# Attention and memory heads of two hybrid layers: one list of units at fixed distances

## The chip, the core and the metric

The kernel runs on one core of a Trainium2 chip, as one launch. The metric is the device time of that launch in microseconds (us). The engines are PE (matrix products, weights loaded by PEld), DVE (vector work), ACT (activations and copies), POOL and SP (which starts the large loads).

## What is computed

Two layers over 256 context tokens and 256 latent tokens (512 rows, four tiles of 128; tiles 0 and 1 are the context), width 1024, all in fp32. The part that matters here is the mixer of each layer, after its input projections:

```python
# context queries see the 256 context keys, latent queries see all 512
s = einsum('qd,kd->qk', q, k) * scale
p = softmax(s);  o = einsum('qk,kd->qd', p, v)     # 6 grouped-query heads, 4 latent heads, dv 64
# 4 memory heads (width 96), both directions; dmat from cumulated gates, tril-masked
w = exp(dmat - m_t) * einsum('td,sd->ts', q, k)
h = (w @ v) / max(|sum(w)|, exp(-m_t))
```

The second layer needs latent queries alone. Around the mixer stand RMS norms with a modulation computed from a condition vector, an output projection, a dense SwiGLU of width 3584 in the first layer, and in the second eight SwiGLU experts of which each token takes two.

## The kernel before

Every engine runs its own instruction list; semaphores tie them. PSUM has eight banks of 128x512 fp32. `plan_banks` walks the same order as the code and gives every product a bank and a turn in it. A producer waits until the bank's earlier occupant was evacuated (`product`), a consumer until it is full (`take_out`).

The `heads` stage works on units. A unit is one head and one tile of 128 queries: kind "A" is a softmax head (ten of them, h below 6 grouped-query, the others latent), kind "M" a memory head. Tiles 0 and 1 have 256 keys, tiles 2 and 3 have 512. `mixer_units` puts 40 A units and 16 M units into one order in layer 0, 20 and 8 in layer 1, the M units spread evenly among the A units. Each unit goes through

- scores on PE (L956, L959 for A, L963 for M), into bank 0 or 1 for A, bank 3 for M;
- for A: row maximum on DVE (L1873), exponential with row sum on ACT (L1433), into `PA`, two buffers;
- for M: three exponentials of decays on ACT (L1441, L1442, L1444) into `EF` and `EB`, one buffer each, which wait for a masked diagonal from POOL; then on DVE the products with the scores (L1845, L1847), three small operations, and two operations (L1861, L1862) that combine them into `WT`;
- transposes on PE (L974), bank 2 for A, bank 4 for M, and their copy by ACT (L1417) into `PT` or `PTM`, one buffer each;
- values on PE (L989), bank 5 for A, bank 6 for M;
- output on DVE (a reciprocal L1833 and a multiply L1834 for A, a copy L1838 for M).

On PE the step of a unit is: its scores, then the values of the unit two before it of the same kind, then the transposes of the unit before it of the same kind. ACT does the unit's exponential (or decays) and then the copy of the transposes of the previous unit of that kind. DVE does the row maximum (or the products), a pending combine, and the output of the unit two before of the same kind. After the last unit each kind is finished in turn.

Two other works are mixed in. `decay_rows` makes two 512-wide products (L946) for the next memory head in bank 7, each copied by ACT (L1422); it is called once ahead of the loop and at three M units per layer. A modulation step (L819, eight products) or the closing step of one (`turn_modulation`, L830, sixteen products two columns wide) follows some units: ten steps in layer 0, five in layer 1, spread evenly over the units. Their weights come through the same ring of six slots that feeds all other weights, filled by SP in the order of use.

After the heads, `out_project` takes squares of the memory outputs on ACT, normalises on DVE, and transposes (L1034) and multiplies on PE.

## Time and profile before

| | |
|---|---|
| median of 3 runs | 2357.25 us (2354.44 to 2359.21) |
| profiled execution: own time | 2356.24 us |
| its span | 2354.4 us (1.8 us lie around the span) |
| PE, DVE, ACT busy over the span | 2226.9, 1469.2, 1217.0 us |
| heads of layer 0: 248.75 to 418.60 us | 169.85 us |
| heads of layer 1: 1157.20 to 1263.60 us | 106.40 us |

The table is read as one execution's account. A stage's length is taken from the start of its first product (L946) to the start of the first product of the next stage (L1024). "Idle before" in a row is the time an engine stood still ahead of that group, and the arrow names what ended it. The granted clock is a share of TensorE's 2.4 GHz: 0.50 is 1.2 GHz.

### The profile page before, as it was taken

The page shows a single profiled execution, that of the slowest core. Times are in us where ns is not written, and L with a number is a line of the kernel's source. Part 1 is how long each engine was busy: PE and PEld are TensorE (multiplying, and loading weights), DVE is VectorE, ACT ScalarE, POOL GpSimd, SP SyncE. Part 2 cuts the span into 40 slices and gives each one's busy share as a digit, 9 for nine tenths or more (in the row PEclk, how much of TensorE's full clock was granted, in tenths as well). Part 3 has the DMA queues.
Part 4 walks back from the last instruction along what each step waited for, and adds up shares of the span by engine and source line. Part 5 has one row for each costly group of instructions (what it writes and reads, how often), then busy time and mean ns, then how long its engine had stood idle before and what let it go on. Part 6 is the DMA issues. An engine that isn't in the chain of part 4 may idle for free.

```text
span 2354.4 us, 28542 instructions
## 1 busy us (share of the span) xinstructions
PE 2226.9 (95%) x10512; PEld 1756.3 (75%) x10512; DVE 1469.2 (62%) x1666; ACT 1217.0 (52%) x1264; POOL 53.8 (2%) x105
## 2 busy tenths in 40 slices
PE   4998899889999999999898899999999999999997
PEld 2795456768888888797457688888888787878886
DVE  1446444453434333646354688888888888888886
ACT  2342444343223232434254577777777777777774
POOL 4000000000000000000000000000000000000000
PEclk9998788999999999999798899999999999999999
DMA  9225233223232322122441499999999999999994
GB/s 299 70 92 186 83 108 107 72 80 99 89 107 89 106 85 67 30 88 72 175 144 61 153 353 343 356 349 347 358 345 366 324 372 331 362 333 369 334 356 163
DMA packets 247205, 483.87 MB, mean 206 GB/s; under 512 B 8544, under 2 KB 21488, under 8 KB 247008
## 3 DMA queue, kind: packets, MB, share of 16 engines
q1 hardware_dynamic: 245056, 478.84, 57.7%
q0 software_dynamic: 1392, 1.99, 0.3%
q10 hardware_dynamic: 688, 2.15, 0.3%
q8 instruction: 40, 0.66, 0.1%
q14 instruction: 29, 0.24, 0.0%
HBM read 481.90 MB, written 1.05 MB: 205 GB/s over the span
## 4 chain that ended last, share of the span: by engine, by line
PE 84%; DVE 7%; ACT 4%; issue 2%; DMA 2%; SPq 1%; POOL 0%; DVEq 0%; ACTq 0%; POOLq 0%
PE bank L795 23%; PE bank L797 23%; PE bank L796 23%; PE bank L989 2%; PE bank L819 2%; DMA ring<-in_mod_w 2%; PE bank L830 1%; PE bank L1121 1%; PE bank L956 1%; PE bank L974 1%; SPq L674 1%; PE bank L811 1%; PE bank L1149 1%; PE bank L1114 1%; ACT W1H L575 1%
## 5 line engine op out<-in xcount | busy, mean ns | idle before, releaser
L580 DVE TENSOR_TENSOR W2L<-ring,W2H 128x2048 fp32r<-128x2048 f32 x126 | 288.5, 2290 | 119.7 <-ACT W2H L575 119.7
L580 DVE TENSOR_TENSOR W0L<-ring,W0H 128x2048 fp32r<-128x2048 f32 x126 | 288.7, 2292 | 111.4 <-ACT W0H L575 111.4
L580 DVE TENSOR_TENSOR W1L<-ring,W1H 128x2048 fp32r<-128x2048 f32 x126 | 288.4, 2289 | 95.1 <-ACT W1H L575 95.1
L575 ACT ACTIVATE W2H<-ring 128x2048 fp32r<-128x2048 f32 x126 | 241.5, 1917 | 160.4 <-PE bank L797 154.1
L575 ACT ACTIVATE W1H<-ring 128x2048 fp32r<-128x2048 f32 x126 | 241.7, 1918 | 121.8 <-PE bank L797 121.8
L575 ACT ACTIVATE W0H<-ring 128x2048 fp32r<-128x2048 f32 x126 | 241.7, 1918 | 52.4 <-PE bank L797 52.2
L795 PE MATMUL bank<-W1H,TH 128*128 128x512 f32 x560 | 222.3, 397 | 7.4 <-DVE TL L2047 7.4
L795 PE MATMUL bank<-W2H,TH 128*128 128x512 f32 x560 | 225.1, 402 | 0.0
L797 PE MATMUL bank<-W2H,TL 128*128 128x512 f32 x560 | 218.3, 390 | 0.0
L796 PE MATMUL bank<-W2L,TH 128*128 128x512 f32 x560 | 218.2, 390 | 0.0
L797 PE MATMUL bank<-W1H,TL 128*128 128x512 f32 x560 | 218.1, 389 | 0.0
L796 PE MATMUL bank<-W1L,TH 128*128 128x512 f32 x560 | 218.1, 389 | 0.0
L795 PE MATMUL bank<-W0H,TH 128*128 128x512 f32 x448 | 179.1, 400 | 0.5 <-DVE TL L2025 0.5
L797 PE MATMUL bank<-W0H,TL 128*128 128x512 f32 x448 | 174.9, 390 | 0.0
L796 PE MATMUL bank<-W0L,TH 128*128 128x512 f32 x448 | 174.2, 389 | 0.0
L795 PEld LDWEIGHTS bank<-W1H,TH 128*128 128x128 f32 x560 | 105.1, 188 | 32.5 <-DVE W2L L580 8.9
L796 PEld LDWEIGHTS bank<-W2L,TH 128*128 128x128 f32 x560 | 105.1, 188 | 25.1 <-issue 3.8
L795 PEld LDWEIGHTS bank<-W2H,TH 128*128 128x128 f32 x560 | 105.1, 188 | 25.1 <-issue 3.8
L796 PEld LDWEIGHTS bank<-W1L,TH 128*128 128x128 f32 x560 | 105.2, 188 | 22.6 <-issue 1.4
L797 PEld LDWEIGHTS bank<-W2H,TL 128*128 128x128 f32 x560 | 105.1, 188 | 22.0
L797 PEld LDWEIGHTS bank<-W1H,TL 128*128 128x128 f32 x560 | 105.1, 188 | 21.9
L797 PEld LDWEIGHTS bank<-W0H,TL 128*128 128x128 f32 x448 | 84.1, 188 | 18.2
(329 smaller groups left out, 4029.2 us busy)
## 6 DMA issues: line engine op xcount, KB each, us to landing
ring<-in_moe_wg SPq DMA_DIRECT2D x112, 1024.0 KB, 6.8
ring<-in_moe_wu SPq DMA_DIRECT2D x112, 1024.0 KB, 7.1
ring<-in_moe_wd SPq DMA_DIRECT2D x112, 1024.0 KB, 7.0
ring<-in_mod_w SPq DMA_DIRECT2D x48, 1024.0 KB, 7.7
ring<-in_ffn_wg SPq DMA_DIRECT2D x14, 1024.0 KB, 5.0
ring<-in_ffn_wu SPq DMA_DIRECT2D x14, 1024.0 KB, 5.0
ring<-in_ffn_wd SPq DMA_DIRECT2D x14, 1024.0 KB, 5.0
ring<-in_w_in SPq DMA_DIRECT2D x16, 768.0 KB, 4.2
```

Source lines behind the costliest of these rows:

```text
L575: act.activation(hi, raw, ACT.Copy).then_inc(split_hi, 1)
L580: dve.tensor_tensor(lo, raw, hi.bitcast(F32), ALU.subtract).then_inc(split_lo, 1)
L674: sp.dma_start(slot_ap(slot, nk, w), src).then_inc(slot_full[slot], 16)
L795: pe.matmul(o, x[0], w[0], start=start, stop=False)
L796: pe.matmul(o, x[0], w[1], start=False, stop=False)
L797: return pe.matmul(o, x[1], w[0], start=False, stop=stop)
L811: pe.matmul(o[:, :], ident, cst[:, 0:512], start=True, stop=True)
L819: mm = pe.matmul(o[32 * k:32 * k + 32, :], cwide[:, 4 * half + k, :], w[:, k, :], start=half == 0, stop=half == 1)
L830: mm = pe.matmul(o[:, at:at + 2], rows[:, i, k * P:(k + 1) * P], cst[:, C_QUADS:C_END], start=True, stop=True)
L956: mm = pe.matmul(o[:, 0:nk], GT[p, h % 3, rows], GT[p, 3, 0:nk], start=True, stop=True)
L974: mm = pe.transpose(o[:, b * P:(b + 1) * P], src[:, b * P:(b + 1) * P], ident)
L989: mm = pe.matmul(o[:, 0:n], w[:, b * P:(b + 1) * P], v, start=b == 0, stop=b == nb - 1)
```

## The change

All units of a layer stand in one list, `units`, and a unit's place in it fixes everything. At step i, PE does the scores of unit i, the transposes of unit i-2 and the values of unit i-3; ACT does the decay rows if any, the exponential of unit i-1, the copy of the transposes of unit i-2 and the decays of unit i+1; DVE does the row maximum or the products of unit i, the combine of unit i-1 and the output of unit i-4. The kinds no longer have banks of their own: scores rotate over banks 0, 1, 2, transposes over 3, 4, values over 5, 6. `EF` and `EB` become two buffers each; `WT` goes, as the memory weights now use `PA`; `PT` and the former `PTM` alternate by unit.

Two A heads of a tile with 256 keys form one unit: two score products side by side in one bank, one row-maximum instruction with two results, two exponentials of 256, four transposes and one 512-wide copy, the values of both heads in one bank, one reciprocal and one multiply of 128 columns. Layer 0 so has 30 A units and 16 M units, and its ten modulation steps are spread over 46 units in place of 56. Layer 1 keeps 20 and 8.

```diff
+    return unit[1][0] + 1 if first and unit[1][0] + 1 < MH else None
 
-    mem = [("M", h, t) for h in range(MH) for t in memory_tiles(layer)]
+    att = []
+    for t in query_tiles(layer):
+        together = [(0, 1), (4, 5), (2, 6), (3, 7), (8, 9)]
+        att += [("A", hs, t) for hs in (together if t < 2 else [(h,) for h in range(AH + LH)])]
+    mem = [("M", (h,), t) for h in range(MH) for t in memory_tiles(layer)]
     out, share = [], len(mem) / len(att)
     for i, u in enumerate(att):
...
+
+def ranks(layer):
+
+    seen, out = {"A": 0, "M": 0}, []
+    for u in mixer_units(layer):
+        out.append(seen[u[0]])
+        seen[u[0]] += 1
+    return out
+
+
+TURN_AFTER, VALUES_AFTER, OUT_AFTER = 2, 3, 4
 
 
...
-                plan.add(("mod", *quad, i) if i < 4 else ("modT", *quad), 7)
+        units = mixer_units(L)
+        for i in range(len(units) + VALUES_AFTER):
+            if i < len(units):
+                plan.add(("S", L, units[i]), i % 3)
+                if decay_rows_for(L, units[i]):
+                    for d in range(2):
+                        plan.add(("C", L, decay_rows_for(L, units[i]), d), 7)
+            if 0 <= i - TURN_AFTER < len(units):
+                plan.add(("T", L, units[i - TURN_AFTER]), 3 + i % 2)
+            if 0 <= i - VALUES_AFTER:
+                plan.add(("O", L, units[i - VALUES_AFTER]), 5 + i % 2)
+            if i < len(units) and units[i] in steps:
+                quad, k = steps[units[i]]
...
-        PT = view(hT, 2048, 512)
-        EF = view(hT, 2560, 512)
-        EB = view(hT, 3072, 512)
-        WT = view(hT, 3584, 512)
-        PTM = view(mix, 1600, 512)
+        PT = (view(hT, 2048, 512), view(mix, 1600, 512))
+        EF = (view(hT, 2560, 512), view(hT, 3584, 512))
+        EB = (view(hT, 3072, 512), view(mix, 2240, 512))
...
-        nmax, rsum, rinv, warm = tiny(2), tiny(4), tiny(1), tiny(1)
+        nmax, rsum, rinv, warm = tiny(8), tiny(16), tiny(4), tiny(1)
...
+                def scores(i):
+                    kind, hs, t = units[i]
+                    nk, rows = keys(units[i]), slice(t * P, (t + 1) * P)
+                    o, full = product(("S", L, units[i]))
+                    for x, h in enumerate(hs):
+                        to = o[:, x * nk:(x + 1) * nk]
+                        if kind == "M":
+                            mm = pe.matmul(to, QK[0:MD, h, rows], QK[0:MD, 4 + h, 0:nk], start=True, stop=True)
+                        elif h < AH:
...
+                    mm.then_inc(full, 1)
+
+                def turn(i):
+                    if units[i][0] == "A":
+                        evacuated(pe, ("S", L, units[i]))
                     else:
-                        pe.wait_ge(sem(f"weights_ready{L}"), n + 1)
-                    o, full = product(("T", L, u))
-                    for b in range(2 if t < 2 else NT):
-                        mm = pe.transpose(o[:, b * P:(b + 1) * P], src[:, b * P:(b + 1) * P], ident)
+                        pe.wait_ge(sem(f"weights_ready{L}"), rank[i] + 1)
+                    o, full = product(("T", L, units[i]))
+                    for b in range(len(units[i][1]) * keys(units[i]) // P):
+                        mm = pe.transpose(o[:, b * P:(b + 1) * P], PA[:, i % 2, b * P:(b + 1) * P], ident)
...
+                def values(i):
+                    kind, hs, t = units[i]
+                    evacuated(pe, ("T", L, units[i]))
+                    o, full = product(("O", L, units[i]))
+                    nb = keys(units[i]) // P
...
+                for i in range(len(units) + VALUES_AFTER):
+                    if i < len(units):
+                        scores(i)
+                        if decay_rows_for(L, units[i]):
+                            decay_rows(decay_rows_for(L, units[i]))
+                    if 0 <= i - TURN_AFTER < len(units):
+                        turn(i - TURN_AFTER)
+                    if 0 <= i - VALUES_AFTER:
+                        values(i - VALUES_AFTER)
+                    if i < len(units) and units[i] in steps:
+                        quad, k = steps[units[i]]
+                        if k < 4:
+                            modulation(*quad, k)
                         else:
                             turn_modulation(*quad, MODROW["heads"])
-                for d in done.values():
-                    values(d[-2])
-                    turn(d[-1], len(d) - 1)
-                    values(d[-1])
...
+                def exponentials(i):
+                    n, nk = rank[i], keys(units[i])
+                    act.wait_ge(sem(f"row_max{L}"), n + 1)
+                    o, free = take_out(act, ("S", L, units[i]))
+                    for x in range(len(units[i][1])):
+                        to = slice(x * nk, (x + 1) * nk)
+                        at, to_sum = n % 4 * 2 + x, n % 8 * 2 + x
+                        ins = act.activation(PA[:, i % 2, to], o[:, to], ACT.Exp, bias=nmax[:, at:at + 1],
+                                             accum_out=rsum[:, to_sum:to_sum + 1])
+                    ins.then_inc(free, 1)
+
+                def decays(i):
+                    _, (h,), t = units[i]
+                    n, nk, rows = rank[i], keys(units[i]), DECAY[:, units[i][1][0] % 2]
+                    if n > 1:
+                        act.wait_ge(sem(f"weights_ready{L}"), n - 1)
+                    act.wait_ge(sem(f"diagonal_ready{L}"), diagonals_by(L, n))
+                    if t:
+                        act.activation(EF[n % 2][:, 0:t * P], rows[:, 0, 0:t * P], ACT.Exp, bias=stab[:, 0, t, h:h + 1])
+                    act.activation(EF[n % 2][:, t * P:(t + 1) * P], DIAG[:, :], ACT.Exp, bias=stab[:, 0, t, h:h + 1])\
+                        .then_inc(sem(f"decay_ready{L}"), 1)
+                    act.activation(EB[n % 2][:, 0:nk], rows[:, 1, 0:nk], ACT.Exp, bias=stab[:, 1, t, h:h + 1])\
+                        .then_inc(sem(f"decay_ready{L}"), 1)
+
+                def turned(i):
+                    o, free = take_out(act, ("T", L, units[i]))
+                    n = len(units[i][1]) * keys(units[i])
+                    act.activation(PT[i % 2][:, 0:n], o[:, 0:n], ACT.Copy).then_inc(free, 1)
+
+                if units[0][0] == "M":
+                    decays(0)
+                for i in range(len(units) + TURN_AFTER):
+                    if i < len(units) and decay_rows_for(L, units[i]):
+                        decay_rows(decay_rows_for(L, units[i]))
+                    if 0 < i <= len(units) and units[i - 1][0] == "A":
+                        exponentials(i - 1)
+                    if i >= TURN_AFTER:
+                        turned(i - TURN_AFTER)
+                    if i + 1 < len(units) and units[i + 1][0] == "M":
+                        decays(i + 1)
+                    if i < len(units) and units[i] in steps and steps[units[i]][1] < 4:
+                        quad, k = steps[units[i]]
+                        modulation_row(*quad, k, MODROW["heads"])
...
+                def row_max(i):
+                    n, nk, m = rank[i], keys(units[i]), len(units[i][1])
+                    o, _ = take_out(dve, ("S", L, units[i]))
+                    at = n % 4 * 2
+                    dve.tensor_reduce(nmax[:, at:at + m], o[:, 0:m * nk].rearrange("p (x k) -> p x k", x=m), AX.X, ALU.max, negate=True)\
+                        .then_inc(sem(f"row_max{L}"), 1)
...
+                    at = rank[i] % 8 * 2
+                    r = rinv[:, i % 2 * 2:i % 2 * 2 + m]
+                    then(dve.reciprocal(r, rsum[:, at:at + m]))
+                    if m == 1:
+                        dve.tensor_scalar(to, o[:, 0:64], r, None, ALU.mult).then_inc(free, 1)
+                        dve.tensor_tensor(to, o[:, 0:128].rearrange("p (g d) -> p g d", g=2),
+                                          r.unsqueeze(2).broadcast_to([P, 2, 64]), ALU.mult).then_inc(free, 1)
...
+                def combine(i):
+                    n, nk, nf = rank[i], keys(units[i]), (units[i][2] + 1) * P
+                    w = PA[:, i % 2, :]
+                    if i >= 2:
+
+                        b, k = plan.at[("T", L, units[i - 2])]
                         dve.wait_ge(bank_full[b], k + 1)
...
+                for i in range(len(units) + OUT_AFTER):
+                    if i < len(units):
+                        (row_max if units[i][0] == "A" else weigh)(i)
+                    if 0 < i <= len(units) and units[i - 1][0] == "M":
+                        combine(i - 1)
+                    if i >= OUT_AFTER:
+                        head_out(i - OUT_AFTER)
+                    if i < len(units) and units[i] in steps and steps[units[i]][1] == 4:
+                        turned_modulation(*steps[units[i]][0])
```

## Rows read from the trace of the kernel before

**Rows 1.** The page of the profile: chain that ended last, by engine.

```profile
PE 84%; DVE 7%; ACT 4%; issue 2%; DMA 2%; SPq 1%; POOL 0%; DVEq 0%; ACTq 0%; POOLq 0%
```

**Rows 2.** Windows: length, then busy us of each engine, granted clock, DMA.

```profile
248.75:418.60 169.85, 154.91 (x818) 97.71 (x817) 81.08 (x283) 78.98 (x197) 15.02 (x40) 0.82 0.29 100
1157.20:1263.60 106.40, 97.51 (x497) 61.29 (x497) 46.93 (x141) 50.16 (x105) 7.51 (x20) 0.84 0.23 79
286.20:296.20 10.00, 9.56 (x34) 4.25 (x34) 3.29 (x11) 2.91 (x7) 1.01 (x3) 0.51 0.01 3
375.40:381.40 6.00, 6.00 (x29) 3.01 (x28) 1.14 (x3) 1.38 (x3) 0.00 (x0) 0.50 0.00 0
1178.00:1216.00 38.00, 34.60 (x180) 20.34 (x178) 17.18 (x52) 18.59 (x40) 2.88 (x8) 0.87 0.31 112
```

**Rows 3.** Timeline of PE: start, us, engine, line, shapes, count.

```profile
268.85 0.70 PE L956 MATMUL bank<-mix 64*128 64x256 f32 x2
...
270.20 0.60 PE L963 MATMUL bank<-mix 96*128 96x256 f32 x2
...
314.89 3.63 PE L830 MATMUL bank<-cst,scr 128*128 128x2 f32 x32
...
351.61 1.12 PE L956 MATMUL bank<-mix 64*128 64x512 f32 x2
352.66 1.10 PE L989 MATMUL bank<-mix,hT 128*128 128x64 f32 x8
353.60 0.61 PE L974 MATMUL bank<-cst,hT 128*128 128x128 f32 x4
354.04 1.02 PE L959 MATMUL bank<-bigB 96*128 96x512 f32 x2
...
356.28 1.02 PE L959 MATMUL bank<-bigB 96*128 96x512 f32 x2
...
1222.29 1.02 PE L963 MATMUL bank<-mix 96*128 96x512 f32 x2
...
1224.55 1.92 PE L819 MATMUL bank<-ring,cwide 128*32 128x512 f32 x16
```

**Rows 4.** Groups by line, PE, first layer's heads: busy, idle before, releaser.

```profile
L989 PE MATMUL bank<-mix,hT 128*128 128x64 f32 x144 | 23.7, 308 | 4.7 <-DVE bigA L1834 4.6
...
L989 PE MATMUL bank<-hT 128*128 128x64 f32 x96 | 15.3, 301 | 5.0 <-DVE bigA L1834 3.2 <-ACT hT L1417 1.8
L989 PE MATMUL bank<-mix 128*128 128x96 f32 x96 | 14.2, 287 | 0.5 <-ACT mix L1417 0.5
```

**Rows 5.** The same for the second layer's heads.

```profile
L989 PE MATMUL bank<-mix,hT 128*128 128x64 f32 x96 | 15.6, 316 | 0.3 <-DVE bigA L1834 0.3
...
L989 PE MATMUL bank<-hT 128*128 128x64 f32 x64 | 8.6, 277 | 2.7 <-ACT hT L1417 1.4 <-DVE bigA L1834 1.3
...
L946 PE MATMUL bank<-CS,SELECT 36*128 36x512 f32 x8 | 3.9, 492 | 5.2 <-ACT spare L1422 5.2
```

**Rows 6.** Timeline of DVE over one memory unit and the next softmax unit.

```profile
1200.87 0.69 DVE L1845 CUSTOM_DVE_ANT_0 hT<-hT,bank 128x512 f32<-128x512 f32 x1 [1.60 <-ACT hT L1442]
...
1204.96 0.28 DVE L1834 TENSOR_SCALAR bigA<-bank,small 128x64 f32<-128x64 f32 x1
```

**Rows 7.** Groups by line, DVE and ACT, first layer's heads.

```profile
L1873 DVE TENSOR_REDUCE small<-bank 128x1 f32<-128x512 f32 x20 | 13.7, 686 | 17.6 <-PE bank L956 10.9 <-PE bank L959 6.7
...
L1873 DVE TENSOR_REDUCE small<-bank 128x1 f32<-128x256 f32 x20 | 8.4, 419 | 12.1 <-PE bank L956 11.6 <-PE bank L959 0.4
...
L1433 ACT ACTIVATE hT<-bank,small 128x512 f32<-128x512 f32 x20 | 13.7, 687 | 34.4 <-DVE small L1873 34.4
L1417 ACT ACTIVATE hT<-bank 128x512 f32<-128x512 f32 x20 | 11.9, 593 | 5.5 <-PE bank L974 5.5
L1433 ACT ACTIVATE hT<-bank,small 128x256 f32<-128x256 f32 x20 | 9.5, 473 | 19.7 <-DVE small L1873 19.7
L1433 ACT ACTIVATION_READ_ACCUMULATOR hT<-bank,small 128x1 f32 x40 | 7.7, 193 | 0.0
```

More of the change, by code:

```diff
@@ L122, in decay_rows_for @@
     first = unit[0] == "M" and unit[2] == memory_tiles(layer)[0]
-    return unit[1] + 1 if first and unit[1] + 1 < MH else None
+    return unit[1][0] + 1 if first and unit[1][0] + 1 < MH else None
 def mixer_units(layer):
-    att = [("A", h, t) for t in query_tiles(layer) for h in range(AH + LH)]
-    mem = [("M", h, t) for h in range(MH) for t in memory_tiles(layer)]
+    att = []
[3 more added lines that the diff above has]
+    mem = [("M", (h,), t) for h in range(MH) for t in memory_tiles(layer)]
     out, share = [], len(mem) / len(att)
@@ L946, in decay_rows @@
                         pe.matmul(o[:, :], SELECT[0:36, h * P:(h + 1) * P], CS[0:36, d, :], start=True, stop=True).then_inc(full, 1)
-                def scores(u):
-                    kind, h, t = u
-                    nk = 256 if t < 2 else TOK
-                    rows = slice(t * P, (t + 1) * P)
-                    if kind == "A":
-                        o, full = product(("S", L, u))
-                        if h < AH:
+                def scores(i):
[7 more added lines that the diff above has]
+                        elif h < AH:
@@ L975, in turn @@
                     mm.then_inc(full, 1)
-                def values(u):
-                    kind, h, t = u
-                    evacuated(pe, ("T", L, u))
-                    o, full = product(("O", L, u))
-                    nb = 2 if t < 2 else NT
-                    for b in range(nb):
-                        if kind == "M":
-                            w, v, n = PTM, PMV[:, b, h * MD:(h + 1) * MD], MD
-                        elif h < AH:
-                            w, v, n = PT, PAVCQ[:, b, 64 * (h // 3):64 * (h // 3) + 64], 64
-                        else:
-                            w, v, n = PT, VM[:, b, h - AH, :], 64
-                        mm = pe.matmul(o[:, 0:n], w[:, b * P:(b + 1) * P], v, start=b == 0, stop=b == nb - 1)
+                def values(i):
[3 more added lines that the diff above has]
+                    nb = keys(units[i]) // P
+                    for x, h in enumerate(hs):
+                        for b in range(nb):
+                            if kind == "M":
+                                v, n = PMV[:, b, h * MD:(h + 1) * MD], MD
+                            elif h < AH:
+                                v, n = PAVCQ[:, b, 64 * (h // 3):64 * (h // 3) + 64], 64
+                            else:
+                                v, n = VM[:, b, h - AH, :], 64
+                            at = (x * nb + b) * P
+                            mm = pe.matmul(o[:, x * n:(x + 1) * n], PT[i % 2][:, at:at + P], v, start=b == 0, stop=b == nb - 1)
@@ L990, in values @@
                     mm.then_inc(full, 1)
[L992 to L993 removed]
+                units, rank, steps = mixer_units(L), ranks(L), modulation_steps(L)
                 decay_rows(0)
[L995 to L1008 removed]
+                for i in range(len(units) + VALUES_AFTER):
[11 more added lines that the diff above has]
+                            modulation(*quad, k)
@@ L1408, in heads @@
             def heads(L):
-                count = {"A": 0, "M": 0}
-                before = {"A": None, "M": None}
-                steps = modulation_steps(L)
-                def turned(u):
-                    kind, h, t = u
-                    nk = 256 if t < 2 else TOK
-                    o, free = take_out(act, ("T", L, u))
-                    act.activation((PT if kind == "A" else PTM)[:, 0:nk], o[:, 0:nk], ACT.Copy).then_inc(free, 1)
+                units, rank, steps = mixer_units(L), ranks(L), modulation_steps(L)
                 def decay_rows(h):
@@ L1840, in weigh @@
-                def weigh(u, n):
-                    kind, h, t = u
-                    nk, nf = 256 if t < 2 else TOK, (t + 1) * P
-                    o, free = take_out(dve, ("S", L, u))
+                units, rank, steps = mixer_units(L), ranks(L), modulation_steps(L)
+                def row_max(i):
[4 more added lines that the diff above has]
+                        .then_inc(sem(f"row_max{L}"), 1)
```

143 lines of the change are left out of this document (29 added, 114 removed).

## The prediction

> **What bounds the kernel now.** I read the page first, then the windows of the two heads stages, then the PE timeline inside them, then the groups by line of PE, DVE and ACT. On the page the reader is to see that the chain that ended last is PE for 84% of the span, with DVE at 7% and ACT at 4% [rows 1]. The change touches the two heads stages alone, 169.85 + 106.40 = 276.25 us of the span, so the question is what sets their length.
>
> In the windows PE is busy 154.91 of 169.85 us and 97.51 of 106.40 us; DVE and ACT are busy under half of each stage [rows 2]. PE stands still for 14.9 and 8.9 us. The granted clock is 0.82 and 0.84, which, between 1.0 and 0.5, makes 0.18/0.5 x 169.85 = 61 us and 0.16/0.5 x 106.4 = 34 us at 1.2 GHz [rows 2].
>
> What would PE need at the full clock and without waits? The distance from one unit's first product to the next one's is the cost of a step (scores, values, transposes). With 512 keys a grouped-query unit takes 354.04 - 351.61 = 2.43 us, a latent one 356.28 - 354.04 = 2.24, a memory unit 1224.55 - 1222.29 = 2.26. A grouped-query unit with 256 keys takes 270.20 - 268.85 = 1.35; I take the other 256-key units as half of their 512-key ones, 1.12 and 1.13. A modulation step takes 1.92, a closing step 3.63 [rows 3], a decay product 0.49 [rows 5]. Layer 0 is then 12x2.43 + 8x2.24 + 8x2.26 + 12x1.35 + 8x1.12 + 8x1.13 + 8x1.92 + 2x3.63 + 8x0.49 = 126 us, and layer 1 is 12x2.43 + 8x2.24 + 8x2.26 + 4x1.92 + 3.63 + 8x0.49 = 80 us. The stages exceed that by 44 and 26 us. The two losses above explain it: half of 61 us plus 14.9 makes 45, half of 34 plus 8.9 makes 26. So PE bounds the stages, by its own work (206 us), by a halved clock (about 47 us) and by standing still (24 us). The change can only win from the 71.
>
> **The change part by part.**
>
> *The work itself.* PE's columns are the same: a pair is two score products, four transposes and the same value products. I cost this at zero. On DVE a pair takes one reduction of 0.69 us in place of two of 0.42, and one reciprocal and one multiply fewer; on ACT one copy of 0.593 in place of two, and still two exponentials of 0.473 [rows 7]. Those engines are idle half the time, so what they save is worth nothing directly, and ten pairs would give 1.5 us from the reductions even if it were not hidden. The multiply of 128 columns is not in the trace; between one and two of today's 64-column ones (L1834, 0.28 [rows 6]) it stays under DVE's slack.
>
> *Two banks for the output.* Today values of an A unit wait for the multiply of the A unit before, since all share bank 5: PE's idle time before L989 that L1834 ended is 4.6 + 3.2 = 7.8 us in layer 0 and 0.3 + 1.3 = 1.6 in layer 1 [rows 4, 5]. After it, values of unit u wait for the output of u-2. Does the DVE get there? In a stretch of one memory and two softmax units of 512 keys, PE needs 2.26 + 2x2.33 = 6.9 us. DVE needs 4.4 us for the memory unit with one softmax unit (1200.87 to 1205.24 [rows 6]) and about 1.2 for the other (0.69 [rows 7], 0.28 and a reciprocal), together 5.6. Step by step: after the scores of a memory unit, DVE weighs for 2.0 us and writes an output in 0.45; PE has, before the values that need it, transposes 0.44, values 0.94, scores 1.05 and transposes 0.44 (a unit's first scores, values and transposes start at 351.61, 352.66 and 353.60, the next unit at 354.04 [rows 3]), 2.9 together. In the next step DVE does a maximum, the combine of 1.2 us and an output, 2.35 us, and PE needs 2.4. (The 2.0 and 1.2 split the stretch 1200.87 to 1205.24 less a maximum of 0.69, a copy and an output.) The margins are 0.1 to 0.4 us, so I let 1 us come back. Term: 9.4 - 1 = 8.4 us.
>
> *The tail.* Today the last units are finished kind by kind, and the values wait for the ACT's copies of the transposes: 1.8 + 0.5 us in layer 0, 1.4 in layer 1 [rows 4, 5]. In the new tail, transposes of the next unit and values of the one before lie between a unit's transposes and its values, over 1 us of work against a copy of 0.593 [rows 7]. Term: 3.7 - 0.7 = 3.0 us.
>
> *The decay products.* The second of each pair in bank 7 waits for ACT's copy of the first, 5.2 us in layer 1 [rows 5]. The list does not alter that: ACT reaches the copy after the unit's own decays, as before. Zero. The start, decays first and then the first scores, is likewise the same.
>
> *More distance from scores to transposes.* For a 512-key A unit DVE and ACT need 0.69 + 0.69 + 0.19 = about 1.6 us plus hand-overs; today's cover is the values of an earlier unit and, where the kinds alternate, another unit, so there is little to win here. For a pair they need 0.69 + 2x(0.47 + 0.19) = 2.0 against 1.1 for a single 256-key head, and the cover is two steps, above 2.7 us. Zero. The Trainium skill speaks against the pair (Perfetto Trace Analysis, Optimizing Scalar/DVE Operations): where DVE and ACT are not saturated but cause bubbles on another engine, smaller instructions let work finish sooner. If the pair's 0.9 us of extra latency were exposed ten times, 9 us of the sum would go; the distance of two steps is why I don't count it.
>
> *The decays.* `EF` and `EB` are doubled and issued a step early. Today the products of a memory unit wait for them (1.60 us at 1200.87 [rows 6]). New: they stand behind an exponential and a copy on ACT, and behind them wait the DVE's products, then a maximum, a combine and an output, then PE's values. By the durations, the copy of unit i-2 starts when PE has done its transposes, which is 1.5 us into step i; with 0.59 for the copy and about 0.9 for the first two exponentials (384 and 128 columns, between and below the 0.473 of 256 and the 0.687 of 512 [rows 7]), they are ready 3.0 us into the step, and the next scores end at 2.24 + 1.05 = 3.3. On time by 0.3 us.
>
> *The clock.* Four half-clock stretches follow no stage start and no closing step of a modulation: two in layer 0, of 10.0 and 6.0 us, and two in layer 1 between 1178 and 1216 us, where the granted clock of 0.87 over 38 us makes 0.13/0.5 x 38 = 10 us: 26 in all [rows 2]. PE is busy nearly all of the first two (9.56 and 6.0 us), so full speed would give 13 us. Whether the clock stays up I cannot work out: the stand-stills before values go, those in the decay products stay. Bounds 0 and 13; I take the middle, 6.5. The other 69 us at half clock (both starts, three closing steps) stay, as L830 is unchanged.
>
> *Queues.* In layer 0 a modulation step comes every 4.2 units in place of 5.1. Its weights are ring loads by SP, and the mean DMA share here is 0.29 [rows 2], so they are there in time. POOL's diagonals need 0.9 us each (15.02 us over 16 [rows 2]) and have two steps. Zero.
>
> Sum: 8.4 + 3.0 + 6.5 = 17.9 us. Against the profiled execution's own 2356.2 us (its span is 1.8 us less) that is 2338; the median of the runs shown is 1.0 above the profiled one, so 2339 us.
>
> **The rivals.**
>
> A. *The clock gives nothing.* The stand-stills in the decay products alone bring the half clock back. For it: those waits of 5.2 us in layer 1 stay. Against it: the values' waits of 9.4 us go. Gain 11.4 us, 2345; with less from the values' waits, down to 5 us. Chance 0.2.
>
> B. *The clock gives all and more.* All four stretches go (13), and of the other 69 a part is shortened, since denser work and closer modulation steps bring the clock back sooner; a fifth of it is 14 us, worth 7. With all waits gone (13.1) the gain is 26 to 33, 2323 to 2330; the case begins at 2332. Chance 0.2.
>
> C. *The waits only move.* The list ties the kinds together, so that a slow memory unit holds up softmax units that passed it before; the 11.4 us come back as idle time before L974 or L989, and the clock goes on as now. 24 memory units would have to lose 0.5 us each. Against it: PE's share of busy time. 2357, within 4.7 us (0.2% of 2357, about what this kernel's timing tells from no change). Chance 0.12.
>
> D. *Slower.* The decays on ACT now wait behind a copy that itself waits for PE in the same step. If they come late, DVE holds its maximum and output behind the products, and PE stops before the values of an unrelated unit. The margin worked out is 0.3 us. Each memory unit must lose (17.9 + 4.7)/24 = 0.94 us for the kernel to be slower by over 0.2%; at 1.5 us it is 2356 + 36 - 18 = 2374. For it: the products already wait for these exponentials today. Chance 0.08.
>
> **How the numbers follow.** The forecast, 2339 with its own range of 2332 to 2345, has 0.4. With A and B faster is 0.4 + 0.2 + 0.2 = 0.8, same is C at 0.12, slower is D at 0.08. The range leaves out D and the ends of B and C: 2323, where all waits and half-clock stretches go, to 2358.
>
> **What the profile after would show.** Right: the idle time before L989 that DVE's multiply ends falls from 9.4 us to about 1, none in the tail, stages of about 158 and 100 us, one or two half-clock stretches fewer. Wrong, towards D: idle PE ahead of values, with DVE's products idle behind the decays and 1 us and more each time. Wrong, towards A: idle time gone but a granted clock still near 0.82. The prediction fails most easily in the clock term, which is a third of it, and then in the margins of 0.1 to 0.4 us on DVE.

## The result and the profile after

The changed kernel takes 2320.48 us (median of 4 runs, 2318.86 to 2322.74), the kernel before 2356.47 us (4 runs, 2354.44 to 2359.21). The ratio is 0.9847, with a 95% interval of 0.9835 to 0.986: 36.0 us faster, where 17.9 were forecast and 2323 was the low end of the range. The profiled execution after took 2321.62 us, with a span of 2319.4 us. Ratios and intervals here and below leave out runs in the slower state, over 1.5% above the fastest run of their kernel (one run in all, of small stops).

The page, the chain that ended last by engine, to be held against [rows 1]:

```profile
PE 87%; DVE 6%; ACT 3%; issue 2%; DMA 2%; SPq 1%; POOL 0%; DVEq 0%; ACTq 0%; POOLq 0%
```

Windows after: first the two heads stages, then all the stretches at half clock inside them (length, busy us of PE, weight loads, DVE, ACT and POOL, granted clock, DMA share, GB/s):

```profile
252.18:400.84 148.66, 142.11 (x818) 97.95 (x817) 73.89 (x252) 75.22 (x187) 15.06 (x40) 0.86 0.33 114
1139.97:1231.30 91.33, 86.93 (x497) 56.86 (x497) 45.50 (x140) 48.60 (x105) 7.53 (x20) 0.91 0.27 93
255.80:266.10 10.30, 6.87 (x23) 4.91 (x24) 5.38 (x15) 6.31 (x18) 1.89 (x5) 0.50 0.00 0
316.40:337.00 20.60, 19.91 (x63) 12.74 (x63) 8.52 (x31) 5.89 (x13) 1.01 (x3) 0.52 0.00 1
385.80:396.00 10.20, 10.20 (x37) 7.63 (x36) 3.96 (x17) 3.89 (x10) 0.00 (x0) 0.51 0.00 0
1143.60:1157.20 13.60, 11.73 (x28) 6.11 (x28) 4.80 (x13) 6.92 (x16) 1.88 (x5) 0.51 0.00 0
1218.80:1221.40 2.60, 2.60 (x11) 2.15 (x10) 0.64 (x3) 2.26 (x5) 0.00 (x0) 0.50 0.00 0
```

The stages are 148.66 + 91.33 = 239.99 us against 276.25 [rows 2]: 36.3 us less, so the whole gain lies in them. Three numbers can be read from each such row. *Idle* is length less PE's busy time: 6.5 + 4.4 us, before 14.9 + 8.9. *Half clock* is (1 - clock)/0.5 times the length: 41.6 + 16.4 = 58 us, before 61 + 34 = 95. *Work* is what PE would be busy at full clock, its busy time less half of the half-clock time: 121.3 + 78.7 = 200.0 us, before 204.8. In this execution the gain is therefore 12.9 us of waits, 18.5 us of clock and 4.8 us of work. The clock of a row is printed to 0.01, so half clock is good to about 2 us and work to about 1.

What PE waited for, after, layer 0 (total us, times, longest):

```profile
PE bank L974 <- ACT spare L1434: 4.2, 4, 2.2
PE bank L998 <- DVE hT L1897: 2.0, 2, 1.7
PE bank L1015 <- ACT mix L1463: 0.3, 1, 0.3
```

and layer 1:

```profile
PE bank L974 <- ACT spare L1434: 4.2, 4, 2.1
PE bank L998 <- DVE hT L1897: 0.2, 1, 0.2
```

L974, L998 and L1015 are the lines that were L946, L974 and L989. The values (L1015) no longer wait for DVE's multiply at all, against 9.4 us [rows 4, 5]; in the tail 0.3 us is left, of 4.4 us: the 3.7 us that the prediction counted and, in layer 1 before,

```profile
PE bank L989 <- ACT mix L1417: 0.7, 1, 0.7
```

The decay products (L974) still wait 8.4 us for ACT's copy, in both layers. New is a wait of 2.0 us for the combine (L1897) in layer 0, 1.7 of it for the first one, and 0.2 in layer 1.

A step of the list, in PE's timeline (start, us, line, shapes, count; each fp32 product stands as two instructions, so x2 is one score product):

```profile
304.61 1.12 PE L986 MATMUL bank<-mix 64*128 64x512 f32 x2
305.66 0.66 PE L998 MATMUL bank<-cst,hT 128*128 128x128 f32 x4
306.15 1.00 PE L1015 MATMUL bank<-hT 128*128 128x64 f32 x8
306.99 0.65 PE L983 MATMUL bank<-mix 96*128 96x256 f32 x2
```

Scores, transposes of an earlier unit, values of the one before it: 306.99 - 304.61 = 2.38 us, against 2.43 [rows 3], with no idle time between.

What DVE waited for in layer 0 after, the rows that the decays touch:

```profile
DVE hT L1880 <- PE bank L983: 24.0, 15, 4.1
...
DVE hT L1880 <- ACT hT L1455: 6.1, 1, 6.1
```

The memory products (L1880) wait for the decays once, at the very first memory unit, and for their scores fifteen times: from the second memory unit on the decays are on time.

### The profile page after: what moved, and what is told of

It is laid out like the page before. It is cut to its first block, busy times and chain, and to the rows that moved or that the text cites. A ratio compares the mean times of both kernels' runs of the same rounds, so it can differ in the third digit from the quotient of the medians.

```text
span 2319.4 us, 28339 instructions
## 1 busy us (share of the span) xinstructions
PE 2209.3 (95%) x10512; PEld 1753.3 (76%) x10512; DVE 1460.7 (63%) x1636; ACT 1211.2 (52%) x1254; POOL 54.0 (2%) x105
## 4 chain that ended last, share of the span: by engine, by line
PE 87%; DVE 6%; ACT 3%; issue 2%; DMA 2%; SPq 1%; POOL 0%; DVEq 0%; ACTq 0%; POOLq 0%
PE bank L823 23%; PE bank L825 23%; PE bank L824 23%; PE bank L1015 3%; PE bank L998 2%; DMA ring<-in_mod_w 2%; PE bank L986 1%; PE bank L847 1%; PE bank L858 1%; PE bank L1141 1%; PE bank L839 1%; SPq L702 1%; PE bank L988 1%; PE bank L1169 1%; PE bank L983 1%
```

## The experiments

The question is where 18 us more than forecast come from. Each stage below is read as above; sums over both layers:

| kernel | median us | stages | idle | half clock | work |
|---|---|---|---|---|---|
| before | 2356.47 | 276.3 | 23.8 | 95 | 204.8 |
| after | 2320.48 | 240.0 | 10.9 | 58 | 200.0 |
| after, once more | 2319.37 | 248.9 | 11.0 | 77 | 199.4 |
| one output bank | 2503.76 | 431.9 | 79.2 | 328 | 188.5 |
| distances less one | 2447.55 | 367.4 | 66.7 | 215 | 193.2 |
| single heads | 2335.86 | 249.5 | 11.2 | 70 | 203.2 |
| one decay buffer | 2321.59 | 239.1 | 11.0 | 56 | 200.2 |
| values first | 2346.05 | 268.0 | 22.9 | 80 | 204.9 |
| small stops | 2344.65 | 249.4 | 20.7 | 51 | 203.2 |
| dense after closing step | 2323.33 | 242.3 | 10.9 | 50 | 206.3 |
| dense at start | 2319.15 | 240.1 | 4.9 | 51 | 209.4 |
| closing step in pieces | 2320.46 | 233.2 | 10.8 | 46 | 199.4 |
| both of these | 2310.91 | 231.9 | 4.8 | 35 | 209.4 |
| new order in the old kernel | 2354.73 | 275.3 | 19.9 | 101 | 204.8 |

Stages, idle and clock come from one profiled execution each, the median from all runs, so a row's stages and its median need not move together. Idle time that falls into a half-clock stretch is halved in the work column too, so that column is too low by some us where both are large (188.5, 193.2).

**One output bank.** The changed kernel with bank 5 alone for the values' outputs.

```diff
-                plan.add(("O", L, units[i - VALUES_AFTER]), 5 + i % 2)
+                plan.add(("O", L, units[i - VALUES_AFTER]), 5)
```

> The changed kernel (2320.5 us), with all values in bank 5, so that the values of a unit wait for DVE's output of the unit before. Theory W (PE's stand-stills are the cost, and the halved clock follows them): DVE's output comes behind the row maximum or the combine of the same step, 0.7 to 2.2 us after the scores, against 0.44 us of transposes; idle time before the values returns, some 40 to 60 us over 74 steps, the granted clock of the stages falls from 0.86 and 0.91 to 0.84 or less, and the kernel takes 2355 us or more. Rival K (the clock depends on how the steps follow one another, not on waits): the idle time comes back, the clock stays at 0.86 and 0.91.

2503.76 us, ratio to before 1.0627 (1.0606 to 1.0648). Windows of the stages, then PE's waits in layer 0:

```profile
250.90:516.63 265.73, 215.29 (x817) 138.65 (x817) 73.50 (x252) 77.43 (x189) 15.00 (x40) 0.62 0.18 64
1251.21:1417.41 166.20, 137.40 (x497) 85.24 (x497) 45.64 (x140) 49.67 (x107) 7.49 (x20) 0.62 0.15 51
```

```profile
PE bank L1015 <- DVE bigA L1869: 18.0, 17, 2.2
PE bank L1015 <- DVE bigA L1863: 16.6, 16, 1.9
PE bank L1015 <- DVE bigA L1871: 9.8, 9, 1.8
```

With the list, every unit's values come a step after the last one's and need its output gone, so 42 of layer 0's 46 units wait. The list needs the second bank. What the bank alone would give in the kernel before, no run shows. No wait is longer than 2.2 us, yet the clock falls to 0.62: 68 us more idle time makes the stages 192 us longer, the rest of it 270 us more at half clock.

**Distances less one.** Transposes, values and outputs all one step earlier.

```diff
-TURN_AFTER, VALUES_AFTER, OUT_AFTER = 2, 3, 4
+TURN_AFTER, VALUES_AFTER, OUT_AFTER = 1, 2, 3
```

> The changed kernel with transposes one unit, values two and outputs three units behind the scores, in place of 2, 3 and 4. Theory W: softmax units still hide their 1.6 us behind 2.4 us of PE's work, but the transposes of a memory unit wait for the combine, which DVE makes behind the row maximum of the same step: about 1.9 us at each of 24 memory units, 45 us, and more by the clock, 2355 us or more. Rival B (the second banks bring the gain, the distance does not): within 5 us of 2320.

2447.55 us, ratio 1.0415 (1.0367 to 1.0462). PE's largest waits in layer 0:

```profile
PE bank L998 <- DVE hT L1897: 27.2, 16, 2.0
PE bank L998 <- ACT hT L1443: 10.6, 13, 1.6
```

All 16 memory units make their transposes wait for the combine (L1897), and the softmax units wait for the exponential (L1443). Idle +56 us, stages +127 us: again more than twice. The distance is needed.

**Single heads.** The units of 256 keys in layer 0 as single heads, all else as changed.

```diff
-        att += [("A", hs, t) for hs in (together if t < 2 else [(h,) for h in range(AH + LH)])]
+        att += [("A", hs, t) for hs in [(h,) for h in range(AH + LH)]]
```

> The changed kernel with every softmax head a unit of its own (56 units in layer 0 again), all else of the list kept. Theory W: a step with 256 keys takes PE 1.1 to 1.35 us and DVE and ACT less, two steps of distance cover the 1.6 us to the exponentials, so the time rises by 0 to 4 us (2320 to 2325). Rival P (the pairs bring much of the 36 us): 2330 us or more, with layer 0's stage 10 us longer and layer 1's unchanged at 91.3 us.

2335.86 us, ratio 0.9918 (0.9901 to 0.9934), against 0.9847 with pairs (the intervals are apart): the pairs are worth 15 us.

```profile
249.80:407.91 158.11, 151.33 (x817) 100.80 (x817) 78.84 (x282) 77.22 (x197) 15.01 (x40) 0.83 0.31 107
1151.08:1242.44 91.36, 86.96 (x497) 56.81 (x497) 45.50 (x140) 48.53 (x105) 7.51 (x20) 0.91 0.26 93
```

Layer 1 has no pairs and has the length of after (91.33). Layer 0 is 9.5 us longer; the work is 3.2 us more, the half clock 12 us more. The other 4 us or so of this execution lie in stretches that the edit doesn't touch. Idle time is nearly that of after (6.8 against 6.5 us), but its parts differ:

```profile
PE bank L1015 <- DVE bigA L1863: 1.3, 2, 0.8
PE bank L998 <- DVE hT L1897: 0.9, 2, 0.8
PE bank L1015 <- DVE bigA L1869: 0.3, 1, 0.3
```

Steps of single heads with 256 keys are short, and in three of them the values wait 1.6 us in all for DVE's output, which they never do with pairs; the wait for the combine is 1.1 us less. In the sum a pair gains next to nothing by saving a wait. Rival P holds, Theory W doesn't.

**One decay buffer.** `EF[0]` and `EB[0]` for every unit, and the decays of a memory unit wait until the combine of the one before has read them.

```diff
-                    if n > 1:
-                        act.wait_ge(sem(f"weights_ready{L}"), n - 1)
+                    if n:
+                        act.wait_ge(sem(f"weights_ready{L}"), n)
```

> The changed kernel with one buffer each for the two arrays of decays; the decays of a memory unit again wait for the combine of the one before. Theory W: memory units stand two or three units apart, and only where they stand two apart does the wait bite: 0 to 5 us more (2320 to 2325). Rival D (early decays bring the gain): 10 us more or above, with DVE's products idle behind the decays.

2321.59 us, ratio 0.9862 (0.9845 to 0.9878), idle as after. Doubling these buffers brings nothing that can be measured.

**After, once more,** unedited, to see what of the clock is luck.

> The changed kernel once more, as the yardstick on this chip: 2320 us, stages of 148.7 and 91.3 us, granted clock 0.86 and 0.91. All theories expect the same; what it tells is how far the clock of a stage repeats.

2319.37 us (2315.31 to 2327.34), ratio 0.9838 (0.9822 to 0.9855). The profiled execution, at 2327.34 us the slowest of them:

```profile
249.30:403.63 154.33, 147.78 (x817) 101.95 (x817) 73.99 (x252) 75.21 (x187) 15.06 (x40) 0.83 0.31 110
1142.45:1236.98 94.53, 90.12 (x497) 58.77 (x497) 45.54 (x140) 48.60 (x105) 7.53 (x20) 0.87 0.26 90
```

Idle time and work are within 1 us of the first profile, half clock is 19 us more. One profile so gives the clock's share as 18.5 us and the other as 9. Where the two differ, by stretch of the second:

```profile
254.00:272.00 18.00, 15.64 (x59) 10.03 (x59) 7.55 (x22) 6.19 (x17) 1.88 (x5) 0.53 0.00 1
1190.00:1194.00 4.00, 4.00 (x27) 2.29 (x24) 0.45 (x2) 1.44 (x4) 0.00 (x0) 0.58 0.00 2
```

The start of layer 0 is at half clock for 17 us again, as in the kernel before, and the stretches behind the closing steps are longer than in the first profile; of the four stretches that the prediction's clock term was about (26 us) only 3.4 us is back.

Over all runs the mean clock, times the span, gives 193 us at half clock for before (13 runs) and 167 for after (8 runs): 13 us gained by the clock, 23 by all else. This counts the whole program, also outside the stages: the 252.18 us ahead of layer 0's heads ran at 0.93 in the first profile after, the 248.75 us before the change at 0.95. Waits and work, which repeat, come to 17.7 us in the stages, and would leave 18 of the 36 us to the clock. The two ways don't quite meet; the clock's share is 13 to 18 us.

**Values first.** In PE's step, the values of unit i-3 ahead of the transposes of unit i-2.

```diff
-                    if 0 <= i - TURN_AFTER < len(units):
-                        turn(i - TURN_AFTER)
                     if 0 <= i - VALUES_AFTER:
                         values(i - VALUES_AFTER)
+                    if 0 <= i - TURN_AFTER < len(units):
+                        turn(i - TURN_AFTER)
```

> The changed kernel with the values of unit i-3 ahead of the transposes of unit i-2 in PE's step, the order of the kernel before. Theory L (a step's PE work fell by about 0.07 us because the values' weights are ready in time, whatever the order): work of the stages stays at 121 and 79 us, time within 4 us of 2320. Rival O (the order itself saves the loads, which hide behind the transposes): the stages' work rises by 3 to 5 us, 2323 to 2326.

2346.05 us, ratio 0.9952 (0.9936 to 0.9969): the order inside the step is worth 26 us in the list. Both theories missed by 20 us, as both looked at the weights' loads and neither at waits. The work rose by 4.9 us, which is Rival O's part. Layer 0's window and what PE waited for:

```profile
252.00:419.40 167.40, 153.81 (x817) 100.15 (x817) 74.56 (x252) 76.42 (x189) 15.01 (x40) 0.82 0.29 101
```

```profile
PE bank L974 <- ACT spare L1434: 4.5, 4, 2.2
PE bank L1015 <- DVE bigA L1869: 3.3, 5, 1.1
PE bank L1015 <- ACT mix L1463: 1.9, 4, 0.7
```

Values then start one group of transposes earlier, and DVE's output and ACT's copy are late by some tenths of a us to 1.1 us. That group takes about 0.44 us, so where the values now wait the margin was less than this, as the prediction worked out for DVE (0.1 to 0.4 us). Idle time is 12 us more.

**Small stops.** Every fifth step PE waits until ACT has copied the transposes just made, before it starts the values.

```diff
                         turn(i - TURN_AFTER)
+                        if i % 5 == 0:
+                            evacuated(pe, ("T", L, units[i - TURN_AFTER]))
```

> The changed kernel with PE made to stand still at every fifth step until ACT has copied the transposes just made, 0.7 to 1.5 us each, 10 times in layer 0 and 6 in layer 1. Theory W (even such short stops, spread out, bring the half clock): idle time rises by 10 to 18 us as in the kernel before (14.9 and 8.9 us), and half-clock time rises with it by 20 us or more, so 2340 us or above. Rival K (only long or dense stops count): the idle time alone, 2330 to 2338, granted clock still 0.86 and 0.91.

2344.65 us, ratio 0.9956 (0.9932 to 0.9981). The nine runs compared go from 2324.2 us at a mean clock of 0.970 (the one profiled) to 2351.7 at 0.958. By the clock alone 0.012 of 2350 us is 0.024 x 2350 us at half clock, half of it lost: 28 us. So the same program differs by 27 us in nothing but when its clock falls. In the profiled run the stops cost only themselves:

```profile
245.90:399.31 153.41, 140.56 (x818) 95.47 (x817) 73.79 (x252) 75.36 (x187) 15.06 (x40) 0.89 0.31 110
1137.01:1233.02 96.01, 88.17 (x498) 57.01 (x497) 45.52 (x140) 48.86 (x105) 7.53 (x20) 0.91 0.25 88
```

Its idle time is 9.8 us more than after, its stages 9.4 us longer, its clock no worse (Rival K). By the median the same stops cost 24 us (Theory W). The stops are in every run, the loss by the clock is not.

**Dense after the closing step.** Two products of 512 columns which nobody reads, put behind the closing step.

```diff
                             turn_modulation(*quad, MODROW["heads"])
+                            keep_warm(("S", L, units[i + 1]), 2)
```

> The changed kernel with two extra 512-wide products, which nobody reads, behind each of the three closing steps of a modulation (1.7 us at 2.4 GHz, 3.4 at 1.2). Theory C1 (thin products two columns wide bring the half clock, and dense ones end it soon): the stretches of 20, 10 and 3 us behind the closing steps shrink by 15 us or more in all, worth 8 us or more, less 5 to 8 us for the extra products: 2312 to 2320. Theory C2 (what comes right behind a closing step doesn't matter): 2325 to 2329, the cost of the extra products alone.

2323.33 us, ratio 0.9858 (0.9841 to 0.9874). Windows after the closing steps of layer 0 and layer 1:

```profile
310.00:340.00 30.00, 29.31 (x135) 18.78 (x134) 10.31 (x35) 11.31 (x27) 2.74 (x7) 0.72 0.02 3
1208.00:1232.00 24.00, 24.00 (x155) 18.09 (x155) 13.98 (x45) 11.82 (x29) 1.01 (x3) 1.00 0.21 81
```

Behind layer 1's closing step the half clock is gone, behind layer 0's second one it fell from 10 to 3 us (382 to 387 us). Behind layer 0's first one it is 0.28/0.5 x 30 = 17 us in place of 20, but in two parts, the clock being full in between:

```profile
318.00:324.00 6.00, 5.40 (x28) 3.24 (x26) 4.29 (x16) 3.05 (x6) 0.67 (x2) 1.00 0.00 0
324.00:339.00 15.00, 14.91 (x53) 8.53 (x54) 4.04 (x14) 5.54 (x14) 1.20 (x4) 0.54 0.00 1
```

The three stretches so lost 14 us, close to what Theory C1 wanted, and the start of layer 1, where nothing was changed, went from 14 to 20 us. The median lies between the two theories' ranges. The added products cost what the clock gives: work +6 us.

**Dense at the start.** The same products between the first decay products and in the third step, where PE waits for ACT and for the first combine.

```diff
                     for d in range(2):
+                        if (h, d) == (1, 1):
+                            keep_warm(("S", L, units[1]), 2)
...
+                    if i == 2:
+                        keep_warm(("S", L, units[3]), 2 - L)
```

> The changed kernel with three (layer 0: four) extra 512-wide products, which nobody reads, in the two places at the start of each stage where PE stands still 2.2 and 0.2 to 1.7 us for ACT's copy of the decay rows and for the first memory unit. Theory S (those stand-stills bring the half clock of 10 to 14 us at each start): it goes or shrinks, 5 to 12 us faster, 2308 to 2315. Rival S2 (the products and transposes that follow are too thin to keep the clock, whatever fills the gap): the start stays at half clock, 2320 to 2324.

2319.15 us, ratio 0.9854 (0.9839 to 0.9869).

```profile
250.00:268.00 18.00, 18.00 (x92) 10.38 (x92) 9.23 (x28) 10.62 (x29) 2.90 (x8) 0.91 0.12 34
```

The waits are filled and the start of layer 0 loses only 0.09/0.5 x 18 = 3 us at half clock in place of 10. In layer 1 the start stays at full clock and the half clock comes later, from 1158 to 1168 us. Nothing is gained in the sum: the start changes as Theory S has it, the time as Rival S2 has it.

**The closing step in pieces.** Its 16 thin products are cut in four of 4, each two units behind its own modulation step. The modulation steps move with it: eight are spread over layer 0's units where ten steps were.

```diff
-    steps = [(quad, i) for quad in quads_in_heads(layer) for i in range(5)]
+    steps = [(quad, i) for quad in quads_in_heads(layer) for i in range(4)]
...
+    return {units[units.index(u) + 2]: step for u, step in steps.items()}
```

> The changed kernel with each closing step of a modulation in the heads (16 products two columns wide, 3.7 us) cut into four of 4 products, each two units behind its modulation step; the work is the same. Theory C1 (the run of 3.7 us of thin products brings the half clock that follows): the stretches of 20, 10 and 3 us behind the three closing steps go, up to 16 us: 2304 to 2314. Theory C2 (the attention steps themselves lose the clock by chance): as many half-clock us at other places, 2318 to 2323.

2320.46 us (2310.25 to 2324.76), ratio 0.986 (0.9845 to 0.9876). Half clock now stands, in layer 0's middle, at 290 to 303 and 327 to 333 us. So half clock also stands where no closing step is. The profiled run, the fastest, has 46 us at half clock; the median shows no gain (Theory C2).

**Both of these together.**

> The extra products at the start and the closing steps in pieces together. If both causes are right their gains add, since the stretches lie apart: 2295 to 2308. If only the closing step counts it equals the kernel with the pieces alone, within 3 us; if neither, 2320 to 2324.

2310.91 us (2301.18 to 2311.44), ratio 0.9799 (0.9782 to 0.9817), below the interval of the changed kernel: 10 us more, where neither part alone showed any. It beats both kernels, but misses the 2295 to 2308 that two added causes would give; none of the three cases fits.

```profile
249.20:395.98 146.78, 144.24 (x825) 97.72 (x825) 74.45 (x258) 75.14 (x187) 15.04 (x40) 0.88 0.33 115
1134.13:1219.24 85.11, 82.82 (x503) 53.97 (x503) 45.93 (x143) 48.44 (x105) 7.52 (x20) 1.00 0.28 100
```

Layer 1 now runs without any half clock, 6.2 us shorter than after, with 4.1 us of extra work in it.

**The new order in the old kernel.** The kernel before, where softmax units now do the transposes of the last unit ahead of the values of the one before, with a second `PT`; its two kinds keep their own queues, banks and distances.

```diff
-                    if len(d) > 1:
+                    if len(d) > 1 and u[0] == "M":
                         values(d[-2])
                     if d:
                         turn(d[-1], len(d) - 1)
+                    if len(d) > 1 and u[0] == "A":
+                        values(d[-2])
```

> The kernel before (2356 us), with one part of the change alone: for softmax units PE does the transposes of the unit before ahead of the values of the unit two before, with a second buffer for the copied transposes; single banks, kinds in banks of their own and single heads stay. Theory W+ (the order gives DVE and ACT 0.4 us more ahead of the values, and stand-stills cost double through the clock): idle time before the values falls from 9.4 us by 3 to 6, and the kernel takes 2340 to 2350 us. Rival B (without the second output banks the order gives nothing, or trades waits at the values for waits at the transposes): 2353 us or more.

2354.73 us (10 runs), ratio 0.9999 (0.9989 to 1.0009): nothing.

```profile
247.80:415.15 167.35, 155.23 (x818) 100.91 (x817) 81.60 (x283) 77.49 (x197) 15.01 (x40) 0.82 0.29 101
1153.30:1261.29 107.99, 100.23 (x498) 62.80 (x497) 47.00 (x141) 49.39 (x106) 7.51 (x20) 0.81 0.22 78
```

```profile
PE bank L978 <- ACT hT L1423: 2.9, 5, 1.2
PE bank L978 <- ACT mix L1423: 2.0, 2, 1.3
...
PE bank L993 <- DVE bigA L1840: 0.3, 1, 0.3
```

Here L978 are the transposes, L993 the values, L1840 the multiply. The values' wait for the multiply falls from 7.8 to 0.3 us, as the second bank did it in the list, and 4.9 us of a new wait for ACT's copy stand against it. Idle time is 3.9 us less in all, half clock 6 us more; over all runs the clock's mean gives 213 us at half clock against 195 for the kernel before, run beside it (13 runs), which is 9 us lost, and the rest gains 9. Less idle time and a worse clock: idle time alone does not set the clock. Rival B holds: without the second banks the order is worth nothing.

## Why the prediction was wrong: the clock and the pairs, not the waits

**What bounds the kernel** held: PE's work, its waits and its half clock, and the 36 us came out of the last two and a little of the first.

**Two banks for the output and the tail** held. 11.4 us were forecast and 12.9 measured. The 9.4 us behind the multiply went to zero, where the prediction left 1 for thin margins, and the tail's 4.4 (of which 3.7 were counted) to 0.3; the decay products, costed at zero, gave 9.6 - 8.4 = 1.2, and the combine took 2.2 back. That the margins are thin is shown by values first; that the list needs the second bank, by one output bank.

**The decays** were on time, as worked out. Rivals C and D are out: no wait came in the place of those removed but 2.2 us for the combine. The doubled buffers are not what does it.

**The clock** is the step that failed. The prediction bounded it by four stretches, 0 to 13 us, took 6.5 and said that the other 69 us at half clock stay. In the first profile of the changed kernel all four stretches went, which is the upper bound of 13 us; in the second all but 3.4 us of them, worth 11.3. That part repeats. The other 69 us are where luck comes in: in the first profile they are 11 us fewer (the start of layer 0 from 17 to 10, behind layer 1's closing step from 10 to 2.6, behind layer 0's first closing step from 17 up to 20.6), worth 5.5; in the second they are 5 us more, which costs 2.4. Together that is 18.5 and 9 us; over all runs it is 13 to 18, the term's upper bound or more, and at least twice what was taken. Rival B had this mechanism ("all four stretches go, and of the other 69 a part is shortened"), with a chance of 0.2; the result lies 2.5 us beyond the end of its case.

**The work itself** is the second step that failed, with the pairs at zero. PE's work fell by 4.8 us. Single heads puts 3.2 us of work back and values first 4.9, so two parts of the change bear on it, and their shares of the 4.8 can't be told apart. The pairs are worth 15 us in all. Over all runs single heads has 190 us at half clock (4 runs) against 167 (8 runs), which is 12 us lost by the clock, and 3 us by the rest; one pair of profiles would not have shown it, as layer 0 of after, once more, has 52 us at half clock and that of single heads 54. The products of a pair are indeed the same as those of two heads, and for latent heads so is the time: a pair's step takes 2.26 us in the trace after, two single ones 2 x 1.14 in that of single heads. What a pair saves is seen with two grouped-query heads, whose scores take 278.59 - 277.53 = 1.06 us up to the next group of products, against 2 x 0.63 (307.52 to 308.15) for single ones:

```profile
277.53 1.13 PE L986 MATMUL bank<-mix 64*128 64x256 f32 x4
278.59 0.44 PE L998 MATMUL bank<-cst,hT 128*128 128x128 f32 x2
```

```profile
307.52 0.70 PE L986 MATMUL bank<-mix 64*128 64x256 f32 x2
308.15 0.44 PE L998 MATMUL bank<-cst,hT 128*128 128x128 f32 x2
```

Where the rest of the 3.2 us is saved, and why single heads bring more half clock, is not shown. The prediction weighed a rule of the Trainium skill (Perfetto Trace Analysis, Optimizing Scalar/DVE Operations), by which breaking up instructions may help where DVE and ACT cause bubbles on another engine. From its own rows it priced the pairs' longer chain at 9 us, were it exposed. Here the rule's condition isn't met, as the distance of two steps hides that chain: PE's idle time is 6.5 us with pairs and 6.8 without.

**What the stops cost.** One output bank, distances less one and values first added 68, 56 and 12 us of idle time, and their stages became 192, 127 and 28 us longer, 2.3 to 2.8 us for each microsecond of standing still. That ratio is no constant: small stops paid 1.0 in its profiled run and 2.5 by the median. In the other direction single heads is rid of 12.6 of the 23.8 us and gains 21 us over the kernel before, 1.6 for each, and the new order in the old kernel is rid of 3.9 and gains nothing that can be measured. A sum in which a removed wait is worth its own length leaves out the clock's share, which comes on top in most of these cases and cannot be worked out from the wait.

**What stays open** is what decides when the clock falls. Single heads has the idle time of after and more half clock; the new order in the old kernel has less idle time than before and more half clock; fill one place (dense at start, closing step in pieces) and the half clock turns up at another; small stops runs anywhere over 27 us. What these share are many short groups of products, with short pauses or none that the trace shows: in the last half-clock stretch of layer 0 after, PE is busy for 10.20 of 10.20 us. The Trainium skill (TensorE: Matmul & The Clock Gate, A second HAM failure mode: psum-queue depth-cycling) tells of a kernel whose TensorE pauses briefly between groups while it cycles through PSUM banks, and whose clock goes back and forth for it. These runs show a clock that goes back and forth; that pauses between groups cause it, they don't show.

## What to carry to other kernels

Give every unit a fixed distance and a bank of its own until its output is read, and put work that is ready (transposes) ahead of work that needs the newest output (values): in this list a margin of tenths of a microsecond is enough, and to miss it by as little costs 26 us. The order pays only together with the banks: in the old kernel it gave nothing. Where TensorE bounds a stage and part of it runs at 1.2 GHz, let the upper bound of a wait's worth be more than twice its length and the lower bound its length or less, and don't call the half-clock stretches elsewhere fixed. Judge the clock by several runs: one profile of the same kernel gave its share as 18.5 us and another as 9.

## What was not expected of the hardware

- Stops of 2.2 us at most, spread over a stage, take its mean clock from 0.86 to 0.62 (one output bank).
- The same program ran in 2324.2 us at a mean clock of 0.970 and in 2351.7 at 0.958 (small stops), with the same data and the same instructions.
- The closing step, 16 thin products of 2 columns that keep PE busy for 3.7 us without a stop, is followed by half clock in all three profiles of before and after, for 2.6 to 24 us. Two wide products behind it removed the stretch in layer 1, cut it from 10 to 3 us at layer 0's second closing step, and interrupted it for 6 us at the first. With the step in pieces half clock came all the same.
- Two changes that each give nothing at the median (2319.15, 2320.46) give 10 us together (2310.91). Why is not shown.
